# Scan stage: where the transposes of the values stand in the order of work

## What was changed

The two events of the transposes of the values, with the yield behind them, are moved from ahead of the diagonal scores to behind the step s = 1 of the loop over levels, which holds the differences of the second level and the factors of the first. The scan has as many steps as before: the diagonal scores and the steps s = 0 and s = 1 come one step earlier, the transposes three steps later, and from s = 2 on every step keeps its place.

```diff
--- before.py
+++ after.py
@@ -256,9 +256,6 @@
             yield
         for _ in range(2):
             yield
-        self.ev("hg_vt", i, 0)
-        self.ev("hg_vt", i, 1)
-        yield
         self.ev("hg_a", i, -1)
         yield
         for s in range(len(LEVELS) + LAG):
@@ -269,6 +266,10 @@
             if 1 <= s <= len(LEVELS):
                 self.ev("hg_fa", i, s - 1)
             yield
+            if s == 1:
+                self.ev("hg_vt", i, 0)
+                self.ev("hg_vt", i, 1)
+                yield
             if s in KHAT:
                 self.ev("hg_kt", i, KHAT.index(s), 0)
                 self.ev("hg_kt", i, KHAT.index(s), 1)
```

## The program it belongs to

```python
def hgrn2_mixer(h_lat, h_ctx, w_in, lb, norm_g, w_o, need_ctx_out):
    ...
    q, v, g, f_fwd, f_bwd = jnp.split(h @ w_in, splits, axis=-1)
    ...
def step(S, xs):                      # per chunk, per head
    qc, kc, vc, gc = xs
    b = jnp.cumsum(gc, axis=2)
    decay = jnp.exp(jnp.where(lower, b[:, :, :, None, :] - b[:, :, None, :, :], -jnp.inf))
    a = jnp.einsum('bhtk,bhtsk,bhsk->bhts', qc, decay, kc)
    o = jnp.einsum('bhts,bhsv->bhtv', a, vc) + jnp.einsum('bhtk,bhkv->bhtv', qc * jnp.exp(b), S)
    b_end = b[:, :, -1]
    S_new = (jnp.exp(b_end)[..., None] * S
             + jnp.einsum('bhsk,bhsv->bhkv', kc * jnp.exp(b_end[:, :, None] - b), vc))
    return S_new, o
```

## The kernel as it stood

| | |
|---|---|
| time before, median of 3 runs | 3615.83 us (3615.3 to 3619.23) |
| the profiled execution's own time | 3617.91 us |
| its span | 3616.1 us |
| TensorE matmul busy | 3336.0 us (92%) |
| VectorE busy | 1741.0 us (48%) |
| ScalarE busy | 1273.7 us (35%) |
| GpSimd busy | 393.6 us (11%) |
| share of the chain that ended last | PE 80%, DVE 7%, ACT 6%, issue 3%, POOL 3%, DMA 1% |

### Its profile

The page is one execution under the profiler, slowest core; times in us unless marked ns, Lnnn a source line. Parts: engine busy times, 40 slices in busy tenths (PEclk is TensorE's granted clock), DMA queues, the critical chain, the costliest instruction groups (busy, mean ns, idle before and its releaser), DMA issues.

```text
span 3616.1 us, 42857 instructions
## 1 busy us (share of the span) xinstructions
PE 3336.0 (92%) x17064; PEld 2767.9 (77%) x17064; DVE 1741.0 (48%) x2602; ACT 1273.7 (35%) x1965; POOL 393.6 (11%) x400
## 2 busy tenths in 40 slices
PE   3888878999998989897999999999989999999898
PEld 3777757888887778786788878887768788877686
DVE  3666667755533576765533333443333333434333
ACT  2444443212123455554322233333332333333322
POOL 1011101000001253533000000002100000011000
PEclk7999989999999999998999999999999999999999
DMA  5222213665621211111233232212213222222132
GB/s 174 85 68 69 62 46 111 194 196 192 193 86 47 69 42 47 43 46 41 91 97 96 89 100 73 73 59 94 73 61 98 96 76 76 70 82 76 53 96 85
DMA packets 107974, 318.75 MB, mean 88 GB/s; under 512 B 28160, under 2 KB 29568, under 8 KB 107264
## 3 DMA queue, kind: packets, MB, share of 16 engines
q1 hardware_dynamic: 107776, 316.00, 28.0%
HBM read 313.86 MB, written 2.10 MB: 87 GB/s over the span
## 4 chain that ended last, share of the span: by engine, by line
PE 80%; DVE 7%; ACT 6%; issue 3%; POOL 3%; DMA 1%; SPq 0%; DVEq 0%; ACTq 0%
PE bank L913 20%; PE bank L915 20%; PE bank L914 20%; PE bank L918 3%; PE bank L920 3%; PE bank L919 3%; PE bank L1107 1%; DVE tmp L1559 1%; PE bank L1126 1%; PE bank L1136 1%; ACT hg_f L1165 1%; PE bank L1008 1%; ACT L1164 1%; PE bank L981 1%; POOL hg_d L1993 1%
## 5 line engine op out<-in xcount | busy, mean ns | idle before, releaser
L913 PE MATMUL bank<-h_high_lat,w_high 128*128 128x512 f32 x2752 | 1137.3, 413 | 66.1 <-DVE h_low_ctx L1565 34.6
L914 PE MATMUL bank<-h_low_lat,w_high 128*128 128x512 f32 x2752 | 1084.4, 394 | 0.0
L915 PE MATMUL bank<-h_high_lat,w_low 128*128 128x512 f32 x2752 | 1084.3, 394 | 0.0
L1513 DVE TENSOR_TENSOR w_low<-w_raw,w_high 128x1024 fp32r<-128x1024 f32 (+2 forms) x440 | 533.8, 1214 | 1124.0 <-ACT w_high L1184 1122.8
L1184 ACT CAST w_high<-w_raw 128x1024 fp32r<-128x1024 f32 (+2 forms) x440 | 450.5, 1025 | 1341.4 <-PE bank L915 867.4
L913 PEld LDWEIGHTS bank<-h_high_lat,w_high 128*128 128x128 f32 x2752 | 524.1, 190 | 173.8 <-issue 63.6
L915 PEld LDWEIGHTS bank<-h_high_lat,w_low 128*128 128x128 f32 x2752 | 523.2, 190 | 113.1
L914 PEld LDWEIGHTS bank<-h_low_lat,w_high 128*128 128x128 f32 x2752 | 525.5, 191 | 79.3 <-issue 8.0
L1525 DVE SCALAR_TENSOR_TENSOR ada_product<-w_raw,c_rows 128x1024 f32<-128x1024 f32 x192 | 246.1, 1282 | 66.7 <-DMA w_raw<-in_ada_w_dram 55.9
L1950 POOL TENSOR_TENSOR rstd<-rstd,square 128x512 f32<-128x512 f32 (+1 forms) x42 | 64.8, 1544 | 1502.6 <-ACT square L1165 1502.2
L918 PE MATMUL bank<-h_high_ctx,w_high 128*128 128x256 f32 x800 | 225.9, 282 | 0.0
(11 more groups left out here) (244 smaller groups left out, 4293.4 us busy)
## 6 DMA issues: line engine op xcount, KB each, us to landing
w_raw<-in_w_in_dram SPq DMA_DIRECT2D x176, 512.0 KB, 3.5
w_raw<-in_ada_w_dram SPq DMA_DIRECT2D x88, 512.0 KB, 3.7
w_raw<-in_ffn_in_dram SPq DMA_DIRECT2D x88, 512.0 KB, 3.6
w_raw<-in_w_ada_dram SPq DMA_DIRECT2D x48, 512.0 KB, 4.5
w_raw<-in_hg_in_dram SPq DMA_DIRECT2D x40, 512.0 KB, 3.6
w_raw<-in_ffn_out_dram SPq DMA_DIRECT2D x32, 512.0 KB, 3.6
w_raw<-in_qkv_dram SPq DMA_DIRECT2D x24, 512.0 KB, 3.6
w_raw<-in_proj_ret_dram SPq DMA_DIRECT2D x16, 512.0 KB, 3.5
```

Of the source, the lines that this page charges most:

```text
L913: e.matmul(lat_b, a, h[:, k, :], start=start, stop=False)
L914: e.matmul(lat_b, a, l[:, k, :], start=False, stop=False)
L915: done = e.matmul(lat_b, b, h[:, k, :], start=False, stop=stop)
L1513: e.tensor_tensor(w_lo[n % 2][:, 0:w], raw[slot][:, 0:w], w_hi[n % 2][:, 0:w].bitcast(F32), ALU.subtract).then_inc(s_lo, 1)
```

## A guess before measuring

The prediction took TensorE, stopped once per head, to bound the stage, with the smaller gain counting for seven heads. 15 us there plus 4.5 us in the last head made 20 us, 0.55%: 3597 us, range 3585 to 3608 us.

## Measured

Change in run time: -0.43%.

The changed kernel took 3601.21 us (median of 5 runs, 3599.17 to 3603.53), the kernel before 3617.07 us beside it. The ratio is 0.9957, with a 95% interval of 0.9945 to 0.9970: 16 us, or 0.43%, faster. The profiled execution of the changed kernel has a span of 3597.4 us.

What follows compares the result with a forecast made beforehand.

Steps and rivals of the forecast that it cites:

- the idle time that the profile names only issue is the wait for VectorE's copy: Ahead of the values' transposes, 2.46 us in the head shown: VectorE's half of the values' copy, behind other work, comes then.
- TensorE then needs the next weights, at about the old time: After product step and scores, TensorE needs the next head's first weights, low half placed at about the transposes' old start.
- TensorE bounds the stage: Scan stage: TensorE's in-order queue stops once per head, 39.1 us over eight heads; filling it gains about 3 us per head.
- the smaller of the two gains counts: Seven heads: of TensorE's about 3 us and GpSimd's 2.0 to 2.5 us earlier start per head, the smaller counts.
- The term of 7 x 2.2 = 15 us: Seven heads: GpSimd's chain starts 2.0 to 2.5 us earlier in each, as first factors come earlier; 15 us in all.
- The term of 4.5 us for the last head: Last head: scores (1.72) and a product step (1.3) leave the chain's front, turned-value copies go later; GpSimd starts 4.5 us earlier.
- The strongest way to the other side: ScalarE's turned-value copies between first and second level factors hold GpSimd 1 to 2 us per head: about 3628 us; slower 0.04.

## Afterwards

### Why the prediction was right, and which term of it was off

The prediction gave 3597 us (3585 to 3608), from a gain of 15 us in seven heads and 4.5 us in the last; measured were 3601.21 us beside 3617.07, 15.9 us less.

**Main cause.** TensorE works through its list in order and stopped in each head at the transposes of the values until VectorE's part of the values' copy was done, 39.1 us over the eight heads. ScalarE's copy of g (one of the stage's five products), VectorE's step on the diagonal scores and the first level's factors waited behind that stop, and GpSimd's chain of differences, which sets the length of a head, behind them. With the transposes moved, TensorE does the last product step of g and the diagonal scores ahead of its stop. The first seven heads went from 413.3 to 401.6 us and the last from 51.5 to 48.0 us, 15.3 us in all. With only the transposes moved, and every other step left in its old place, the kernel took 3603.56 us: it is their place that brings the gain, not the earlier first levels. With the transposes in their old place and only VectorE's copy of the values put 1.6 us earlier, the stop fell to 28.3 us and seven heads gained 10.5 us (3607.07 us for the kernel): up to there a microsecond off the stop was about a microsecond off the heads. The whole change did not pay in full: of the 31.7 us of stop in seven heads 17.9 us came back as a wait for the next head's weights.

**The step "the idle time that the profile names only issue is the wait for VectorE's copy" was right.** With that copy put ahead of the weight's low half on VectorE's list, the stop was 10.8 us shorter over the stage, and the profile names ScalarE's copy of the other part as what ends it in seven heads.

**The step "TensorE then needs the next weights, at about the old time" was right.** TensorE now waits 17.9 us in seven heads for the low half of the weights, up to 2.7 us at a time; the wait ends at 15.7 us of the middle head, where the transposes started at 16.1 us.

**Of "TensorE bounds the stage" and "the smaller of the two gains counts" the second held.** By TensorE's own 3 us per head seven heads would have gained 21 us; they gained what GpSimd's chain gained, head by head within 0.06 us.

**The term of 7 x 2.2 = 15 us, for GpSimd's earlier start in seven heads, was too large: 11.7 us.** In the middle head, on which it was worked out, the gain was 1.35 us; in the others it was 1.2 to 2.05, and 1.67 on the average of the seven, so the sum came nearer than the head it was read from. The prediction names no lengthening of VectorE's instructions. With the change VectorE's list runs beside GpSimd's differences of the second level, and some take longer than before: the weight's low half 1.62 us instead of 1.22, two half factors 1.25 instead of 0.88, together 0.8 us a head. With that GpSimd work left out of the changed kernel these durations fell to 1.21 and 0.87 us (and a multiplication, which had taken 1.10 us beside GpSimd before and after the change, to 0.68), and the heads 2 to 7 took 56.6 us instead of 57.5, 2.6 us less than before the change, where 2.2 had been forecast and 1.75 measured with all the work in place. Left out of the kernel before, it changed nothing (ratio 0.9998): there VectorE waited for TensorE until GpSimd was done, and waited 2.43 us instead of 2.04 without that work. The Trainium skill's page "SBUF — State Buffer", section "Who interferes with whom", says that a VectorE instruction with two inputs in SBUF contends with a GpSimd instruction that reads SBUF, and one with at most one input there does not, outside its two-port modes. The traces agree: of the instructions above, all with two inputs in SBUF, each took longer beside GpSimd, and the diagonal, with one input in PSUM, took 0.68 us beside it and 0.69 without.

**The term of 4.5 us for the last head was too large: 3.5 us.** GpSimd started its third level 4.0 us earlier there, and the rest of the head was 0.5 us longer. What made it longer was not tried.

**The strongest way to the other side did not come.** By it the copies of the turned values would hold ScalarE's exponentials of the second level, and with them GpSimd, by 1 to 2 us in every head, for 3628 us. They do stand between the exponentials of the first two levels on ScalarE now (1450.71, behind 1447.68 and ahead of 1451.46 in the middle head), and VectorE waits 0.20 us ahead of the second level's factors, but GpSimd's start on the fourth level, which waits for these factors, is 1.35 us earlier in that head, not later. With only the diagonal scores put ahead of the transposes, which leaves these copies ahead of the weight's cast and g on ScalarE, the kernel took 3603.06 us and the first seven heads 402.6 us, 1.0 us more than with the whole change.

**A rival that fell.** That TensorE is the bound and a head gains what fills its idle time: with GpSimd's second-level work left out of the changed kernel TensorE waited the same 17.9 us for weights and the heads were 0.9 us shorter.

**What bounds a head now.** VectorE has no gap between the scan of the sums and the factors, and with the first level's factors put ahead of a weight's low half, GpSimd's third level started 1.2 us earlier, but its four differences took 4.09 us instead of 3.16 and the heads gained 0.25 us. That VectorE's and GpSimd's common stretch bounds the head there is what these durations point to. GpSimd's second-level work was worth 0.9 us a head when it was left out; taking work from VectorE was not tried.

### What to carry to other kernels

An engine that is busy for 92% of the time and works in order can still lose time to one wait, and what stands behind that wait for other engines counts for more than the wait itself: ask which copies and factors the stopped engine was holding up. Put what needs the late data behind what the next engines need, even if no instruction is saved.

When a wait is removed, work of VectorE and GpSimd that had been apart in time may come together. Take the durations of VectorE's instructions from a stretch in which GpSimd is as busy as it will be then.

### What the runs showed of the hardware

- VectorE and GpSimd slow each other on the same instructions: VectorE's 128x1024 subtraction takes 1.21 us with GpSimd idle and 1.62 us beside it, its 128x512 multiplication 0.68 and 1.10 us; GpSimd's 128x256 subtraction 0.61 us and up to 1.61 us beside VectorE. The times look like turns of whole instructions: in the middle head of the changed kernel GpSimd's subtraction of 1449.54 to 1451.15 us ends 0.5 us behind VectorE's low half (1450.66), nearly its whole duration alone, and VectorE's two factors behind it are 0.4 us longer. This is read from the times and was not tested by itself. Over the kernel the change made VectorE 6.3 us and GpSimd 5.8 us busier with no instruction added.
- TensorE's granted clock was lower behind its stop: in the middle head of before 1.00 ahead of it (1450.0 to 1453.7 us) and 0.61 behind it (1456.2 to 1459.9), in the last head 0.50 behind a stop of 7.4 us. The eight matmuls of the diagonal scores took 1.91 us there and 1.05 us at a clock of 1.00 in the changed kernel, where they run ahead of the stop.
- The tail of the last head depends on TensorE's clock: behind a stretch at a mean granted clock of 0.67 in both, in which TensorE waited for the factors of each level, the same 24 matmuls took 4.5 us at a mean granted clock of 0.62 with only the diagonal scores put ahead of the transposes, and 2.9 us at 1.00 in the kernel before. That took back 1.6 of 2.1 us that this head had gained. What decides between the two is not shown.
- The heads repeat to a few hundredths of a microsecond (57.46 to 57.52 us in six heads of the changed kernel), where whole executions of one kernel differ by 1.4 to 5.3 us. A cause worth 0.2 us in each of six heads is seen in one trace and hardly in the time. A single head is less sure: the first head of before lasted 57.98 us, and 58.73 us in the run from before with GpSimd's second-level work left out of the other heads, though nothing was changed in it.
